# A decoder layer on eight cores: the normalised input stored by token shift, so that the SSM projection reads it consecutively

## The chip, the cores and the metric

One Trainium2 chip, all eight cores, one program on each; each core computes one prompt sequence and sixteen of the 128 sample sequences. The metric is the device time in microseconds of the slowest core.

## The reference

One layer of a hybrid decoder. Per core the tokens are 16 meta rows, 2048 prompt rows and 16 x 8 sample rows: 2192 tokens of 1024 channels.

```
x  = layer_norm(concat(meta, x_prompt)), layer_norm(x_sample)
proj = x @ w_in + b_in        # columns: u (1024) | glu (2 x 1024) | gate_a (1024) | gate_b (1024)
A: y = Re(C h) + D u, h a diagonal complex SSM over time; z = gelu(y); za = z * sigmoid(z @ w_glu + b); pa = za @ w_a_out
B: glu = c * sigmoid(g); causal depthwise conv (31 taps) -> layer_norm -> silu -> pb = cv @ w_b_out + b
mix = (sigmoid(gate_a) * pa + sigmoid(gate_b) * pb) @ w_o + b_o
x  = LN1(ALPHA * x + mix);  x = LN2(ALPHA * x + squared_relu_mlp(x))
```

It returns x for prompt and sample tokens, the last SSM states and the last 30 rows of the conv's input.

## The kernel before, in words

**Layout.** XB holds the normalised input in bf16: 128 partitions (a channel of a block) x 8 channel blocks (kc) x 2192 tokens in order of time. The tokens are cut in five tiles: four of 440 and a last one of 432, whose first 128 are the sample tokens (TOK0, NT_OF, lines 151 and 152). It lives in one allocation with ZT and MX, which take its place later.

**Entry.** The input comes in 18 pieces of 128 rows (the first has 16). VectorE takes moments and normalises; TensorE transposes a piece into two PSUM banks of four channel blocks each; ScalarE (`entry_tr`, line 1397) empties the first, VectorE (`entry_tr`, line 1667) the second, each with four instructions of 128 columns that apply gain and bias and write XB. Pieces of a tile are worked off while GLU of the tile before runs.

**Order of TensorE** (`pe_program`): GLU of tiles 0 and 1; u of tiles 0 and 1 (stage U0, 16 chunks); GLU of tiles 2, 3, 4; u of tiles 2 to 4 (U1, 32 chunks); conv (40 units); gate_b (stage GB, 40 units); the conv branch's output (BO, 40); gate_a (GA, 40); the SSM's output (64 chunks); its GLU (L1337), its output matrix; w_o and the MLP. `dense` (line 1144) is one unit of 128 output channels: eight matmuls of 440 (432) columns into one PSUM bank. GLU takes two banks a channel block, `ga_` and `gb_`; ScalarE writes sigmoid of gb_ to SG (line 1535), VectorE multiplies (`glu`, line 1848) into GL, SP stores GL to the scratch tensor gsc. For the last tile the sample part goes to GNEW and from there to GLUS. The gates are written by ScalarE (lines 1573 and 1581) to ga(t) and gb(t), which later VectorE instructions (lines 2039, 2066, 2070) read in order of time.

**u** (`u_chunk`, line 1162). The SSM works on steps of eight tokens, held as halves of four: partition 32 s + c of u's bank is channel c of the token at shift s of each four. So a chunk of 32 channels is made by four matmuls at four column groups of the array (32 columns each, tile_position (0, 32 s)), and group s reads every fourth token from t0 + s on:

```
for s in range(4):
    ins = MM(PS[32 * s:32 * s + 32, b, qq * n:(qq + 1) * n],
             lhsT=wmat("in", q // 16)[:, kc, 32 * (q % 16):32 * (q % 16) + 32],
             rhs=XB[:, kc, t0 + s:t1:4], ...
```

In U0 n is 220 and a chunk has two such channel groups (64 matmuls); in U1 n is 328 and it has one (32 matmuls). Both have 1024 matmuls. ScalarE and VectorE empty the chunks in turn.

**What else sets the order around it.** PSUM banks are handed out in one written-out order (`bank_plan`, line 239): six in a ring, each with a wait for the one six places earlier. Between the chunks of U0, `pre_b` builds the SSM's input weights in eight steps, of which steps 3 to 7 fall in U0: ScalarE pads products into WPE (line 1417), TensorE transposes them (line 1116), ScalarE evacuates to WTE (line 1440), SP stores to winsc; GpSimd (lines 1035 to 1037) and VectorE (line 1795) form the products of the next step once ScalarE has read theirs. SP's program is one list: the stores of u (`us_store`), then the first load of winsc into WA (line 820). `ssm_in` (line 1178) makes the SSM's input of a tile in four parts, each with a load of 1 MB into the one buffer WA; tile 0's parts lie in GLU of tiles 2 and 3, tile 1's in U1 behind chunks 2, 8, 14 and 20. Emptying tile t's part (lines 1483 and 1874) waits for the scan of tile t-1 (G_SCAN), which reads the same buffer XH. A scan is four run steps, here on VectorE (`run_step`, line 1878; tile 0's in GLU of tile 3, tile 1's behind chunks 22, 24, 26 and 28 of U1), and then `scan_carry` (line 986) on GpSimd, which takes some 45 us a tile. Line 1394 and line 1395 are ScalarE's helper, 1635 VectorE's.

The conv (`conv`, line 1201) also uses four column groups of 32, with consecutive operands of 440 columns (last tile: 16 runs of 8 from line 1218, and 304 from line 1220). Its inputs X4 are loaded from gsc; that of channel block 0 on SP once tile 1's last SSM input has been made, and the later ones from ScalarE's queue.

## Time and profile before

| | |
|---|---|
| time, median of 3 runs | 1648.31 us (1648.23 to 1651.04) |
| span of the profiled execution (its slowest core, from first to last instruction) | 1644.6 us |
| spans of the eight cores | 1628.4 to 1644.6 us |
| TensorE busy | 1346.3 us, 82% |
| VectorE busy | 892.2 us, 54% |
| ScalarE busy | 468.8 us, 29% |
| GpSimd busy | 375.7 us, 23% |
| moved by DMA | 164.80 MB, mean 100 GB/s |

The profiled execution's own time is given as its span. Busy times are a mean over stages with different limits, so the profile is read by stretches: which engine is full in one, and what ended its waits. In rows of the timeline "x192" says how many like instructions follow one another, the second number is the time from the first's start to the last's end, and the bracket is the idle time before them with the one who ended it. In tables by line the mean is one instruction's own duration; matmuls overlap, so their pitch is read from starts.

### The profile page before, as it was taken

How to read it: one execution, taken by the hardware profiler on the slowest of the kernel's cores; microseconds unless marked ns; L12 is line 12 of the kernel's file. 1: busy time of each engine (PE TensorE's matmuls, PEld its weight loads, DVE VectorE, ACT ScalarE, POOL GpSimd, SP SyncE). 2: the span in 40 equal slices, each digit the busy share in tenths (PEclk: the TensorE clock that was granted, in tenths of full speed). 3: DMA queues.
4: the chain of work that ended last, by engine and by line, in shares of the span. 5: the costliest groups of instructions: out<-in, count | busy, mean ns of one | idle time of the engine just before them, and what ended most of it. 6: DMA issues, size and time to landing. Idle time of an engine off the chain costs nothing.

```text
span 1644.6 us, 29309 instructions; the slowest of 8 cores (1628.4 to 1644.6 us)
## 1 busy us (share of the span) xinstructions
PE 1346.3 (82%) x11094; PEld 728.2 (44%) x11094; DVE 892.2 (54%) x1552; ACT 468.8 (29%) x829; POOL 375.7 (23%) x369
## 2 busy tenths in 40 slices
PE   3659988797455587968895999889899999999995
PEld 2326644355233343434454555354444544544442
DVE  5775358127849356865100369886633233234886
ACT  2326342112132345621343420022300401401322
POOL 4314101804700818800720000000000000000434
PEclk9779999999678698979997999999999999999998
DMA  8724551576898452105558423400222112112112
GB/s 179 171 77 116 129 156 40 115 200 159 199 206 211 101 126 54 45 23 138 168 159 231 96 58 134 106 4 23 52 52 44 34 26 52 27 26 52 78 65 77
DMA packets 58822, 164.80 MB, mean 100 GB/s; under 512 B 14623, under 2 KB 31199, under 8 KB 50333
## 3 DMA queue, kind: packets, MB, share of 16 engines
q1 hardware_dynamic: 44461, 102.73, 20.7%
q0 software_dynamic: 6160, 41.44, 14.2%
q10 hardware_dynamic: 8064, 18.77, 5.4%
q8 instruction: 91, 1.49, 0.4%
q14 instruction: 46, 0.38, 0.1%
HBM read 162.56 MB, written 38.72 MB: 122 GB/s over the span
## 4 chain that ended last, share of the span: by engine, by line
PE 54%; DVE 22%; DMA 9%; issue 7%; ACT 3%; POOL 3%; ACTq 1%; DVEq 1%; SPq 0%; POOLq 0%
PE PS L1148 24%; PE PS L1158 16%; PE PS L1172 5%; PE PS L1337 4%; DMA X<-sgsc 2%; DMA XJ<-usc 2%; DMA WSL<-winsc 2%; DVE XH L1635 1%; DVE XH L1893 1%; DVE SCR L1890 1%; DVE SCR L1635 1%; DMA W<-wall 1%; DVE CSE L1827 1%; DVE G L1929 1%; DVE LN L1953 1%
## 5 line engine op out<-in xcount | busy, mean ns | idle before, releaser
L1158 PE MATMUL PS<-WSL,H 128*128 128x512 bf16 x1088 | 241.5, 379 | 9.0 <-DVE H L2078 9.0
L1395 ACT ACTIVATE H<-PS,VECS 128x432 bf16<-128x432 f32 (+1 forms) x160 | 98.4, 622 | 311.8 <-PE PS L1148 311.8
L958 POOL DMA_DIRECT2D WSL<-wall x26 | 14.6, 561 | 743.3 <-PE PS L1158 312.6
L1148 PE MATMUL PS<-XB,WSL 128*128 128x440 bf16 (+1 forms) x800 | 163.0, 363 | 21.1 <-DMA W<-wall 8.2
L1158 PEld LDWEIGHTS PS<-WSL,H 128*128 128x128 bf16 x1088 | 106.0, 98 | 138.3 <-issue 11.0
L2152 DVE TENSOR_TENSOR R<-PS,R 128x512 f32<-128x512 f32 x136 | 94.0, 691 | 124.1 <-PE PS L1158 124.1
L2078 DVE TENSOR_TENSOR H<-H 128x432 bf16<-128x432 bf16 (+1 forms) x160 | 69.9, 446 | 127.7 <-ACT H L1395 127.0
L1172 PE MATMUL PS<-XB,WSL 128*32 128x220 bf16 (+1 forms) x2048 | 128.5, 423 | 9.4 <-ACT XH L1394 9.0
L1148 PE MATMUL PS<-X,WSL 128*128 128x432 bf16 (+1 forms) x640 | 122.9, 354 | 5.6 <-DVE X L2134 5.6
L1220 PE MATMUL PS<-X,WSL 128*32 128x440 bf16 (+1 forms) x1280 | 82.1, 406 | 53.7 <-DMA X<-sgsc 32.6
L1148 PEld LDWEIGHTS PS<-XB,WSL 128*128 128x128 bf16 x800 | 79.8, 101 | 98.0 <-issue 35.2
L1148 PE MATMUL PS<-X,WS 128*128 128x432 bf16 (+1 forms) x640 | 119.6, 347 | 0.0
L1148 PE MATMUL PS<-XB,W 128*128 128x440 bf16 (+1 forms) x480 | 103.1, 370 | 9.2 <-DVE GL L1860 9.2
L1172 PEld LDWEIGHTS PS<-XB,WSL 128*32 128x32 bf16 x2048 | 74.1, 114 | 57.8 <-issue 18.1
L1148 PEld LDWEIGHTS PS<-X,WSL 128*128 128x128 bf16 x640 | 63.3, 99 | 63.7 <-issue 10.6
L1148 PEld LDWEIGHTS PS<-X,WS 128*128 128x128 bf16 x640 | 62.6, 98 | 55.0
L1220 PEld LDWEIGHTS PS<-X,WSL 128*32 128x32 bf16 x1280 | 46.1, 113 | 78.4 <-issue 68.2
L1148 PEld LDWEIGHTS PS<-XB,W 128*128 128x128 bf16 x480 | 49.4, 104 | 56.4 <-issue 21.1
L1148 PE MATMUL PS<-CVN,WSL 128*128 128x440 bf16 (+1 forms) x320 | 64.1, 361 | 12.4 <-ACT CVN L1395 12.0
L1395 ACT ACTIVATE G<-PS,VECS 128x440 bf16<-128x440 f32 (+1 forms) x80 | 48.6, 627 | 59.9 <-PE PS L1148 59.7
L1158 PE MATMUL PS<-WSL,MX 128*128 128x512 bf16 x272 | 64.3, 378 | 0.0
L967 POOL TENSOR_TENSOR XH<-XH,SCR 128x320 f32<-128x320 f32 (+3 forms) x60 | 61.4, 1024 | 8.6
(213 smaller groups left out, 2029.8 us busy)
## 6 DMA issues: line engine op xcount, KB each, us to landing
WSL<-wall POOLq DMA_DIRECT2D x26, 1024.0 KB, 10.7
X<-gsc ACTq DMA_DIRECT2D x24, 523.0 KB, 15.6
WSL<-winsc SPq DMA_DIRECT2D x12, 1024.0 KB, 9.1
WA<-winsc SPq DMA_DIRECT2D x8, 1024.0 KB, 7.0
XS<-xp SPq DMA_DIRECT2D x15, 512.0 KB, 10.5
R<-xp SPq DMA_DIRECT2D x15, 512.0 KB, 5.4
yp<-R SPq DMA_DIRECT2D x15, 512.0 KB, 2.6
WS<-wall POOLq DMA_DIRECT2D x5, 1024.0 KB, 9.1
```

Source lines behind the costliest of these rows:

```text
L967: step(POOL.tensor_tensor(out=x, in0=x, in1=m2[:, :, ::-1, :], op=ALU.add))
L1148: ins = MM(PS[:, b, 0:nt], lhsT=wm[:, kc, o4 * 128:(o4 + 1) * 128], rhs=rhs[:, kc, :], start=(kc == 0), stop=(kc == 7))
L1158: ins = MM(PS[:, b, :], lhsT=cols(act, 128 * r, 128)[:, kc, :], rhs=wm[:, kc, :], start=(kc == 0 and bias is None), stop=(kc == 7))
L1172: ins = MM(PS[32 * s:32 * s + 32, b, qq * n:(qq + 1) * n], lhsT=wmat("in", q // 16)[:, kc, 32 * (q % 16):32 * (q % 16) + 32], rhs=XB[:, kc ...
L1220: ins = MM(PS[op, b, ns:nt], lhsT=lhsT, rhs=xv[:, jj, TOK0[t] + 4 * g:TOK0[t] + 4 * g + npr], start=(g == 0 and t < LAST), stop=(g == 7), ...
L1337: ins = MM(PS[:, b, 0:NT_OF[t]].rearrange("p (t k) -> p t k", t=TC), lhsT=wm[:, kc, 128 * (oc % 4):128 * (oc % 4) + 128], rhs=zt(t)[:, kc] ...
L1395: return ACT.activation(out=out, in_=in_, func=func, bias=bias, scale=scale)
L1635: dv(TTm(out=out, in0=a, in1=b, op=op))
L1827: ins = TTm(out=dst[sl, :, :, gm, :], in0=p0[sl], in1=p1[sl], op=ALU.add if ri == 0 else ALU.subtract)
L1890: TTm(out=m1, in0=x[:, :, :, :, l - 1], in1=same(ARP, ns), op=ALU.mult)
L2078: TTm(out=h, in0=h, in1=h, op=ALU.mult).then_inc(*D_HD.inc(q, k))
L2152: TTm(out=half(r, h), in0=PS[:, BANK["f2", q, 2 * r + h], :], in1=half(r, h), op=ALU.add).then_inc(*D_F2.inc(q, 2 * r + h))
```

## The change

XB's tokens are stored by shift: channel block kc keeps four runs of 548 tokens (NHTOT), run s holding the tokens s, s + 4, s + 8 and so on. The pieces of the entry are written so: each instruction reads its bank with a step of four and writes four runs. u's moving operand becomes consecutive. GLU and the gates read a tile as four runs of 110 (108) tokens, so their banks hold the tokens by shift; ScalarE and VectorE read those banks in order and write GL, GNEW, ga and gb in order of time, that is with a step of four elements. SG stays by shift. Weights, PSUM's order, waits and DMAs are as before.

```
+    def by_shift(t):
+        return view(XB, TOK0[t] // 4, [(NTOT, NCH), (NHTOT, 4), (1, NT_OF[t] // 4)])
+    def shifts(bank, t):
+        return PS[:, bank, 0:NT_OF[t]].rearrange("p (s h) -> p s h", s=4)
+    def in_order(ap):
+        return ap.rearrange("p (h s) -> p s h", s=4)
+    def xb_piece(kc, c0, rows):
+        return view(XB, kc * NTOT + c0 // 4, [(NHTOT, 4), (1, rows // 4)])
...
+        def dense_xb(key, wm, o4, t):
+            b = bank(key)
+            x = by_shift(t)
+            for kc in range(8):
+                ins = MM(shifts(b, t), lhsT=wm[:, kc, o4 * 128:(o4 + 1) * 128], rhs=x[:, kc], start=(kc == 0), stop=(kc == 7))
+            return ins
...
-                                 rhs=XB[:, kc, t0 + s:t1:4], start=(kc == 0 and qq == 0), stop=(kc == 7),
+                                 rhs=view(XB, kc * NTOT + s * NHTOT + t0 // 4, [(1, n)]), start=(kc == 0 and qq == 0), stop=(kc == 7),
...
-                dense(("ga_", t, k), wmat("in", 2 + k // 4), k % 4, x, NT_OF[t])
-                dense(("gb_", t, k), wmat("in", 4 + k // 4), k % 4, x, NT_OF[t]).then_inc(*P_GLU.inc(t, k))
+                dense_xb(("ga_", t, k), wmat("in", 2 + k // 4), k % 4, t)
+                dense_xb(("gb_", t, k), wmat("in", 4 + k // 4), k % 4, t).then_inc(*P_GLU.inc(t, k))
...
-            dense(("gb", 0, k), wm, oc % 4, tokens(XB, t), NT_OF[t]).then_inc(*P_GB.inc(0, k))
+            dense_xb(("gb", 0, k), wm, oc % 4, t).then_inc(*P_GB.inc(0, k))
...
-            dense(("ga", 0, k), wm, oc % 4, tokens(XB, t), NT_OF[t]).then_inc(*P_GA.inc(0, k))
+            dense_xb(("ga", 0, k), wm, oc % 4, t).then_inc(*P_GA.inc(0, k))
...
-                ins = act(XB[:, kc, c0:c0 + rows], PS[:, b, kc * 128:kc * 128 + rows], AF.Identity, V("ln_in_b", kc),
+                ins = act(xb_piece(kc, c0, rows), in_order(PS[:, b, kc * 128:kc * 128 + rows]), AF.Identity, V("ln_in_b", kc),
...
-            act(gb(t)[:, oc, :], PS[:, BANK["gb", 0, k], 0:NT_OF[t]], AF.Sigmoid, V("b_in", 32 + oc)).then_inc(*A_GB.inc(0, k))
+            act(in_order(gb(t)[:, oc, :]), shifts(BANK["gb", 0, k], t), AF.Sigmoid, V("b_in", 32 + oc)).then_inc(*A_GB.inc(0, k))
...
-            act(ga(t)[:, oc, :], PS[:, BANK["ga", 0, k], 0:NT_OF[t]], AF.Sigmoid, V("b_in", 24 + oc)).then_inc(*A_GA.inc(0, k))
+            act(in_order(ga(t)[:, oc, :]), shifts(BANK["ga", 0, k], t), AF.Sigmoid, V("b_in", 24 + oc)).then_inc(*A_GA.inc(0, k))
...
-                ins = DVE.tensor_scalar(out=XB[:, kc, c0:c0 + rows], in0=PS[:, b, k4 * 128:k4 * 128 + rows],
+                ins = DVE.tensor_scalar(out=xb_piece(kc, c0, rows), in0=in_order(PS[:, b, k4 * 128:k4 * 128 + rows]),
...
+            a = shifts(BANK["ga_", t, c], t)
+            g = SG[:, c % 2, 0:NT_OF[t]].rearrange("p (s h) -> p s h", s=4)
...
-                dv(DVE.scalar_tensor_tensor(out=GNEW[:, c, :], in0=PS[:, bA, 0:128], scalar=V("b_in", 8 + c),
-                                            in1=SG[:, c % 2, 0:128], op0=ALU.add, op1=ALU.mult))
+                dv(DVE.scalar_tensor_tensor(out=in_order(GNEW[:, c, :]), in0=a[:, :, 0:32], scalar=V("b_in", 8 + c),
+                                            in1=g[:, :, 0:32], op0=ALU.add, op1=ALU.mult))
...
-            DVE.scalar_tensor_tensor(out=GL[:, c, 0:npr], in0=PS[:, bA, ns:nt], scalar=V("b_in", 8 + c),
-                                     in1=SG[:, c % 2, ns:nt], op0=ALU.add, op1=ALU.mult).then_inc(*D_GLU.inc(t, c))
+            DVE.scalar_tensor_tensor(out=in_order(GL[:, c, 0:npr]), in0=a[:, :, ns // 4:], scalar=V("b_in", 8 + c),
+                                     in1=g[:, :, ns // 4:], op0=ALU.add, op1=ALU.mult).then_inc(*D_GLU.inc(t, c))
```

## Rows read from the trace of the kernel before

**Rows 1.** The two dies: median span, granted TensorE clock.

```profile
die 0 (median of its cores): 1639.5 us, clock 0.921
die 1 (median of its cores): 1635.3 us, clock 0.926
```

**Rows 2.** The page's chain that ended last: share of the span by engine.

```profile
PE 54%; DVE 22%; DMA 9%; issue 7%; ACT 3%; POOL 3%; ACTq 1%; DVEq 1%; SPq 0%; POOLq 0%
```

**Rows 3.** First u stage: us, busy (instructions) by engine, PEclk, DMA share, GB/s.

```profile
139.00:197.00 58.00, 56.35 (x1101) 39.28 (x1101) 19.85 (x30) 29.39 (x48) 16.09 (x14) 1.00 0.41 108
```

**Rows 4.** TensorE in order of time, u (L1172), SSM input, conv (L1220): start, us, what.

```profile
154.88 9.68 PE L1172 MATMUL PS<-XB,WSL 128*32 128x220 bf16 x192
164.49 1.07 PE L1116 MATMUL PS<-IDB,WPE 128*128 128x128 bf16 x16
...
324.83 4.88 PE L1172 MATMUL PS<-XB,WSL 128*32 128x328 bf16 x64 [8.99 <-ACT XH L1394]
...
330.65 14.25 PE L1172 MATMUL PS<-XB,WSL 128*32 128x328 bf16 x192
344.83 1.08 PE L1196 MATMUL PS<-U,WA 128*128 128x55 bf16 x32
...
360.01 1.06 PE L1196 MATMUL PS<-U,WA 128*128 128x55 bf16 x32
...
386.64 4.70 PE L1220 MATMUL PS<-X,WSL 128*32 128x440 bf16 x96
...
394.00 0.25 PE L1218 MATMUL PS<-X,WSL 128*32 128x128 bf16 x4
...
394.19 0.25 PE L1218 MATMUL PS<-X,WSL 128*32 128x128 bf16 x4
```

**Rows 5.** ScalarE and GpSimd in order of time in the first u stage.

```profile
151.08 2.56 ACT L1394 ACTIVATE WPE<-TA 64x512 bf16<-64x512 f32 x4
152.48 1.06 POOL L1035 TENSOR_TENSOR TA<-BBR,PW 128x512 f32<-128x512 f32 x1 [4.12 <-ACT WPE L1394]
...
154.59 1.94 ACT L1394 ACTIVATE WTE<-PS 128x1024 bf16<-128x1024 bf16 x2 [0.96 <-PE PS L1116]
154.70 1.57 POOL L1037 TENSOR_TENSOR TA<-TA,TB 128x512 f32<-128x512 f32 x1
```

**Rows 6.** The chain that ended last, in order of time: start, us, what.

```profile
199.56 8.48 DMA WA<-winsc
...
221.42 7.00 DMA WA<-winsc
...
906.93 61.75 PE PS L1337 x320
968.67 31.23 PE PS L1148 x168
```

**Rows 7.** VectorE in order of time in the second u stage.

```profile
324.16 0.62 DVE L1874 COPY XH<-PS 128x440 f32<-128x440 f32 x1 [21.01 <-POOL HCAR L1006]
...
364.23 1.54 DVE L1890 TENSOR_TENSOR SCR<-XH,ARP 128x704 f32<-128x704 f32 x1
...
371.36 1.52 DVE L1890 TENSOR_TENSOR SCR<-XH,ARP 128x704 f32<-128x704 f32 x1
```

**Rows 8.** Groups of instructions by line and form: busy us, mean ns, idle before.

```profile
L1395 ACT ACTIVATE G<-PS,VECS 128x440 bf16<-128x440 f32 x64 | 39.3, 628 | 53.2 <-PE PS L1148 53.1
...
L1860 DVE SCALAR_TENSOR_TENSOR GL<-PS,VECS,SG 128x440 bf16<-128x440 f32 x32 | 21.4, 673 | 51.2 <-ACT SG L1395 49.6 <-DVE XH L1893 0.7 <-DVE AI2P L1764 0.2
...
L1893 DVE TENSOR_TENSOR XH<-XH,SCR 128x704 f32<-128x704 f32 x12 | 17.7, 1476 | 1.3
L1890 DVE TENSOR_TENSOR SCR<-XH,ARP 128x704 f32<-128x704 f32 x12 | 17.5, 1455 | 0.6 <-DVE KWE L1843 0.3
...
L1874 DVE COPY XH<-PS 128x440 f32<-128x440 f32 x16 | 9.9, 616 | 37.6 <-POOL HCAR L1006 21.0 <-PE PS L1196 15.6 <-DVE CSE L1827 1.0
L2066 DVE TENSOR_TENSOR LNA<-PS,G 128x440 f32<-128x440 f32 x16 | 9.8, 613 | 1.6 <-PE PS L1148 0.6
```

More of the change, by code:

```diff
@@ L1266, in pe_program @@
         for t in range(NTI):
-            x = tokens(XB, t)
             PE.wait_ge(*A_TR.at(PIECES[t][-1]))
@@ L1848, in glu @@
         def glu(t, c):
-            nt = NT_OF[t]
             ns, npr = new_tokens(t)
-            bA = BANK["ga_", t, c]
+            a = shifts(BANK["ga_", t, c], t)
+            g = SG[:, c % 2, 0:NT_OF[t]].rearrange("p (s h) -> p s h", s=4)
             DVE.wait_ge(*A_SG.at(t, c))
```

## The prediction

> **What bounds the kernel now.** I read the two dies first, then the chain of work that ended last, then busy time by stretches, then TensorE in order of time in the stages that the diff touches. The dies lie close together and at nearly one clock [rows 1], so this execution can be read as it stands; its span is 1644.6 us, 3.7 us under the median of 1648.3 us, and I carry these 3.7 us to the end. TensorE holds 54% of the chain and VectorE 22% [rows 2]: no one engine bounds the whole, so each stage has to be read for itself. The diff changes u's matmuls, in two stages: tiles 0 and 1 (139 to 197 us) and tiles 2 to 4 (295 to 394 us), with the GLU of tiles 2 to 4 between them. In the first TensorE is busy 56.35 of 58 us, at a granted clock of 1.00 [rows 3].
>
> **What u's stride costs.** All matmuls compared here are four column groups of 32 at a time, with a weight load each. u with 220 columns: 192 start in 9.61 us (from 154.88 to the next group at 164.49), 50.1 ns each; with 328 columns 192 in 14.18 us, 73.9 ns each [rows 4]. So 108 more columns cost 23.8 ns: 0.22 ns a column, times four groups 0.88 ns, and nothing is left that doesn't grow with the columns (220 x 0.22 = 48.5 of 50.1 ns). It is therefore not the weight load, nor an issue limit. The conv matmuls beside it have the same form with a consecutive operand of 440 columns: 96 take 4.70 us, less one matmul's own 0.35 us 45.8 ns from start to start, 0.42 ns a column for four groups [rows 4]. 0.42 ns is a column at 2.4 GHz, so conv's clock is the upper level, and u's first stage had it too [rows 3]. The stride of four halves u's rate. For small matmuls conv's last tile shows how close starts can come: eight (four of 128 columns, four of 304) in 0.19 us, 24.4 ns each [rows 4].
>
> After the change I take 24.4 ns for 220 columns (0.42 x 220 / 4 = 23.1 lies under what is shown) and 35 ns for 328 (0.42 x 328 / 4 = 34.5). TensorE loses 1024 x (50.1 - 24.4) = 26.3 us in the first u stage and 1024 x (73.9 - 35) = 39.8 us in the second: 66 us. About half of it comes out at the end, as follows.
>
> **First u stage.** A chunk is 64 matmuls: 3.2 us now, 1.56 us then. Between chunks stand five blocks that build the SSM's input weights: ScalarE pads (2.56 us), TensorE transposes (1.0 us), ScalarE evacuates (1.94 us), GpSimd forms the next products from 152.48 to 156.27, and VectorE its own beside them [rows 5]. A block comes every 7.9 us now. Walked through with chunks of 1.56 us, TensorE waits for the pads before each of the five (1.9, 2.2, 0.7, 1.8, 0.7 us) and a block comes about every 6.5 us. The last transposes start near 171 us, not 186, and three more chunks follow. In sum: 26.3 us of matmuls less, the waits of now gone (58 - 56.35 = 1.7), 7.3 us of new ones: **-20.7 us**. ScalarE's own 29.4 us here [rows 3] are the floor, so at most -25; if the blocks come only 1 us sooner than now, -15. What follows is moved whole, since the next thing, the load of the SSM weights on SP, stands behind u's last store (issued at 199.56, and landing 8.48 us later [rows 6]); the weights' stores had landed before.
>
> **Second u stage.** In coordinates of before, GpSimd's scan of tile 0 ends at 324, when VectorE and ScalarE may empty the banks of tile 1's SSM input (VectorE waited 21.0 us for it [rows 7]). TensorE ran out of banks and stood 8.99 us [rows 4]. The scan's end isn't moved by faster chunks (its start hangs on the GLU stages), so the seven chunks before it win nothing and the wait grows to about 16 us. From 324.8 on, 14 chunks of 1.12 us stand for 14 of 2.36 us: -17.3 us for TensorE. But between them lie three loads into one weight buffer; with 7 to 8.5 us each [rows 6], and the matmuls that release it, they come every 9 us, and the chunks now take 6.7 us. I take 2 us for that, and 3 us more for a clock that may have fallen over the long wait (half rate on two chunks and an SSM input): **-12.2 us** for the start of VectorE's run steps, 352 for 364.23. Between -10 and -16. From there VectorE sets the pace: four steps of 7.1 us, each followed by two evacuations [rows 7]. Their spacing stays, the remaining chunks win nothing, and conv's fourth bank waits for VectorE as it did. The scan of tile 1, the stores of u and the setup of the output weights hang on the same end, so the later chain moves as a whole. conv's first input is loaded after the last of those SSM matmuls (360.01, conv starts at 386.64 [rows 4]): it had 25 us and would have some 20. I charge nothing, and up to 5 us in the range.
>
> **What the change adds.** (a) GLU and gate matmuls, 1280 of them, read four runs of 110, not one of 440. The nearest row is the matmul that reads eight runs of 55: 61.75 us / 320 = 193.0 ns, against 31.23 / 168 = 185.9 ns for consecutive ones [rows 6], 1.0 ns for each of seven breaks. Three breaks are 3.0 ns, 3.9 us in all; two thirds lie where TensorE sets the end: **+2.6 us**. From 0 to 3.9. (b) VectorE and ScalarE read the transposes' banks with a step of four floats. VectorE's L2066 reads its bank with a step of 55 floats in 613 ns, L1874 reads one in order in 616 ns [rows 8]: free, 0. These are the path on which GLU waits for its tile; if they were a third longer (0.13 us on some 140 of them), I would expect a third of that at the end, 6 us. (c) GLU, its new rows and the gates write bf16 elements 8 bytes apart: 40 + 8 on VectorE, 80 on ScalarE. No row shows such a write. Floats written 20 bytes apart (L1893, 1476 ns) cost as much as the step of the same size that writes in order (L1890, 1455 ns) [rows 8]. The upper bound is that such an instruction takes twice its 0.67 us (0.63 us on ScalarE [rows 8]), the lower is nothing. I take 0, by the nearest row. ga's writes stay hidden even at twice 0.63 us, behind 8 x 186 ns = 1.49 us of TensorE. No DMA, wait or place in a queue is added or moved.
>
> **Sum.** 1644.6 - 20.7 - 12.2 + 2.6 = 1614.3, and 3.7 around it: **1618 us**.
>
> **Rivals.**
> 1. *The scattered writes cost double*: 40 x 0.67 us for GL on VectorE and 40 x 0.63 us for gb on ScalarE, 52 us. Half of it has a wait behind it, of which half again is met by slack in the loads: +13 us, 1631. For it: L1860 is slower than other sources of 440 (673 ns against 613 [rows 8]), so it isn't limited as they are. Chance 0.10.
> 2. *The blocks between the chunks bind harder*: the pads come no sooner than 7 us apart, or the second stage's loads at once collide with stores. Then -12 and -8, 1631. Chance 0.05.
> 3. *The stride isn't the cause*, u stays at 50 and 74 ns and only the breaks are paid: 1648.3 + 2.6 = 1651. Against it: conv's rows at half the price. Chance 0.04.
> The Trainium skill, SBUF — State Buffer, section Door 1: The DMA port swizzle, says in its note on cachelines that a line has 16 bytes, and that bf16 may be stepped by up to eight elements at full speed as two hits a line suffice; a step of four would then be free. On that page's figure the result would be this third rival's 1651; the trace disagrees with it, 0.88 against 0.42 ns a column.
> 4. *Slower*: a bf16 element alone in its word is read, merged and written back, and the instruction takes three times as long. Its place is GLU on VectorE, and gb on ScalarE, between conv and the branch. 40 x 1.34 = 54 us on VectorE, two thirds of it with TensorE waiting, 36; 40 x 1.26 = 50 us on ScalarE, half of it, 25. 1618 + 61 = 1679. It decides from +0.7 us an instruction on, where 40 x 0.7 x (2/3 + 1/2) = 33 us have used up the gain. Against it: no write in the profile costs so much. Chance 0.06.
>
> **Numbers.** The forecast has 0.75. It alone reaches from 1606 (-25, -16, +0 and a little less) to 1628 (-15, -10, +3.9 and 1 to 2 of clock or load). With rivals 1 and 2 the range is **1606 to 1636**; it leaves out rivals 3 and 4. A measurement of this kernel tells about 0.2%, 3.3 us. Faster 0.90 (forecast, 1, 2), same 0.04 (rival 3), slower 0.06 (rival 4).
>
> **What would show it.** u's 220-column group should start every 24 to 25 ns, its 328-column group every 34 to 36; new waits for ScalarE's WPE between the chunks, some 7 us in all; the u stage 21 us shorter; the wait for ScalarE's XH, 9 us now, at about 16; the first run step of U1 33 us earlier than 364.23, the GLU matmuls at 189 ns, SG, GL and XB as long as now. Wrong is the forecast if u's pitch stays (3), if GL or G is over 1.2 us (1, 4), or if the 33 us are there when conv starts and gone by its end: then something in conv that I took to move along, a load of X, stood still.

## The result and the profile after

The changed kernel takes 1642.28 us (median of 20 runs), the kernel before in the same comparison 1651.88: the ratio is 0.9938, 95% interval 0.9921 to 0.9955. That is some 10 us faster, where 30 were forecast, and the time lies above the forecast's range. The profiled execution ran 1643.05 us with a span of 1642.0. (Some executions of every kernel here, up to 9% longer, are disturbed ones: the medians hold them, the ratios leave them out.)

The dies, then the chain that ended last by engine, then the first u stage by the view of busy time in stretches (as in [rows 1 to 3]):

```profile
die 0 (median of its cores): 1629.3 us, clock 0.911
die 1 (median of its cores): 1634.7 us, clock 0.910
```

```profile
PE 51%; DVE 22%; DMA 10%; issue 8%; ACT 4%; POOL 3%; ACTq 1%; DVEq 1%; SPq 0%; POOLq 0%
```

```profile
144.00:188.00 44.00, 33.42 (x1110) 29.22 (x1103) 22.29 (x32) 29.14 (x48) 15.71 (x14) 0.97 0.48 140
```

The stage lasts 44 us for 58, TensorE is busy 33.4 of them for 56.35, ScalarE does its 29 us as before. TensorE in order of time, against [rows 4]:

```profile
143.81 3.20 PE L1195 MATMUL PS<-XB,WSL 128*32 128x220 bf16 x128
149.08 1.05 PE L1131 MATMUL PS<-IDB,WPE 128*128 128x128 bf16 x16 [2.08 <-ACT WPE L1416]
...
177.36 3.47 PE L1195 MATMUL PS<-XB,WSL 128*32 128x220 bf16 x129
184.01 2.24 PE L1195 MATMUL PS<-XB,WSL 128*32 128x220 bf16 x63 [3.17 <-issue]
...
317.06 4.56 PE L1195 MATMUL PS<-XB,WSL 128*32 128x328 bf16 x64 [11.78 <-ACT XH L1416]
...
338.04 1.65 PE L1219 MATMUL PS<-U,WA 128*128 128x55 bf16 x32 [6.62 <-DMA WA<-winsc]
...
352.74 6.04 PE L1195 MATMUL PS<-XB,WSL 128*32 128x328 bf16 x126 [3.03 <-issue]
362.80 6.13 PE L1195 MATMUL PS<-XB,WSL 128*32 128x328 bf16 x126 [4.02 <-issue]
...
371.80 1.67 PE L1243 MATMUL PS<-X,WSL 128*32 128x440 bf16 x32
```

128 matmuls of 220 columns take 3.20 us, 25 ns each for 50.1; the waits for ScalarE's pads (WPE) are there. New in u is a kind of wait that the forecast did not have: "issue", in which no semaphore and no engine holds the matmul back. The one before the stage's last 63 matmuls is 3.17 us on this core and 2.84 to 6.19 us on the eight. The chain in order of time, for the two new waits:

```profile
180.83 3.17 issue
184.01 2.24 PE PS L1195 x63
...
322.71 14.87 DMA WA<-winsc
```

The groups by form, against [rows 8], show what the evacuations cost now:

```profile
L1417 ACT ACTIVATE G<-PS,VECS 128x440 bf16<-128x440 f32 x64 | 76.6, 1250 | 25.4 <-PE PS L1172 25.3
L1882 DVE SCALAR_TENSOR_TENSOR GL<-PS,VECS,SG 128x440 bf16<-128x440 f32 x32 | 37.9, 1197 | 49.4 <-ACT SG L1417 47.5 <-DVE XH L1915 0.7 <-DVE SM L1657 0.4
...
L1417 ACT ACTIVATE XB<-PS,VECS 128x128 bf16<-128x128 f32 x68 | 25.4, 459 | 21.7 <-PE PS L1116 21.7
L1695 DVE TENSOR_SCALAR XB<-PS,VECS 128x128 bf16<-128x128 f32 x68 | 22.8, 399 | 0.6 <-PE PS L1116 0.6
```

GL takes 1197 ns for 673, the gates 1250 for 628; XB, which is read from PSUM with a step of four floats and written consecutively within a run, is not dear (459 and 399 ns, before 463 and 398). What GL's 0.52 us do to VectorE in the first GLU stage shows in busy time by stretches; the first fence is before, the second after (DVE is the third busy time):

```profile
33.00:139.00 106.00, 71.27 (x360) 39.40 (x360) 70.85 (x174) 40.97 (x72) 27.14 (x16) 0.80 0.55 133
```

```profile
35.00:144.00 109.00, 72.21 (x367) 39.08 (x369) 76.05 (x174) 41.20 (x72) 26.75 (x16) 0.80 0.51 126
```

TensorE's work there is the same; VectorE has 5.2 us more for the same 174 instructions, and the stage is 3 us longer. The same engine brings in the next tile: by the view of waits TensorE's transposes wait 22.0 us in this stretch for the rows that VectorE normalises (XS), before 19.1; and in GLU of tiles 2 to 4 TensorE waits 14.9 us for VectorE (XS 9.0, GL 5.9), before 8.8 (7.1 and 1.7).

**Where the time went.** I followed the start of the same matmul, counted from the first, in each kernel, and took the median over the six of the eight cores whose matmul records are complete. Times in us; the columns after "before" are differences to it, those of the experiments are used further down.

| start of | before | changed | e1 | e2 | e4 | e6 | e7 | e9 |
|---|---|---|---|---|---|---|---|---|
| GLU, tile 1 | 85.3 | +4.0 | +1.2 | +4.5 | +2.2 | +1.0 | +0.1 | -0.4 |
| first u stage | 139.2 | +5.0 | +0.8 | +5.9 | +2.1 | +1.1 | +0.1 | -0.1 |
| GLU, tile 2 | 197.4 | -9.3 | -13.1 | +5.6 | -11.3 | -17.8 | -13.5 | -18.2 |
| GLU, tile 3 | 238.4 | -6.8 | -11.2 | +7.9 | -10.8 | -10.0 | -12.7 | -13.5 |
| second u stage | 294.7 | -3.1 | -12.2 | +10.5 | -12.1 | -9.2 | -13.5 | -15.3 |
| conv, 98th matmul | 392.3 | -11.5 | -23.3 | +9.3 | -21.9 | -21.1 | -22.7 | -24.2 |
| gate_b | 573.5 | -9.9 | -23.5 | +10.8 | -22.9 | -21.6 | -28.4 | -30.0 |
| gate_a | 771.1 | -9.8 | -23.8 | +13.1 | -25.4 | -22.1 | -30.5 | -31.7 |
| end | 1638.9 | -8.2 | -24.3 | +12.7 | -22.6 | -21.7 | -28.6 | -33.7 |

Each column is one execution, so 2 or 3 us of it are chance, and the execution of before was one of its faster ones. The changed kernel gains 14.3 us in the first u stage and 8.4 from the second's start to conv, loses 5.0 before the first (1.3 of it ahead of GLU) and 6.2 in GLU of tiles 2 to 4, and over the gates, with their doubled evacuations, the difference stays (-9.9 and -9.8).

The traced execution of before is not the right measure for every column. The record has the spans of all eight cores for each execution; over those that the ratios rest on, each comparison with its own executions of before, the median core changes so: e1 -28.5 us, e2 +10.4, e4 -28.0 (the kernel before at 1643.2 there); e5 -23.4, e6 -20.9, e7 -29.2, e9 -30.6 (1638.4 and 1638.3). The traced one of before has 1638.9, so the table understates what e1 and e4 gain by 4 to 5 us, and overstates e2's cost by some 2.

### The profile page after: what moved, and what is told of

It is laid out like the page before. It is cut to its first block, busy times and chain, and to the rows that moved or that the text cites. A ratio compares the mean times of both kernels' runs of the same rounds, so it can differ in the third digit from the quotient of the medians.

```text
span 1642.0 us, 29309 instructions; the slowest of 8 cores (1618.4 to 1642.0 us)
## 1 busy us (share of the span) xinstructions
PE 1296.5 (79%) x11094; PEld 706.6 (43%) x11094; DVE 907.5 (55%) x1552; ACT 514.4 (31%) x829; POOL 375.3 (23%) x369
## 3 DMA queue, kind: packets, MB, share of 16 engines
q1 hardware_dynamic: 44461, 102.73, 20.7%
q8 instruction: 91, 1.49, 0.4%
## 4 chain that ended last, share of the span: by engine, by line
PE 51%; DVE 22%; DMA 10%; issue 8%; ACT 4%; POOL 3%; ACTq 1%; DVEq 1%; SPq 0%; POOLq 0%
PE PS L1163 18%; PE PS L1181 16%; PE PS L1172 6%; PE PS L1359 4%; DMA X<-sgsc 2%; PE PS L1195 2%; DMA WSL<-winsc 2%; DMA XJ<-usc 2%; DVE CSE L1849 1%; DVE XH L1657 1%; DMA WA<-winsc 1%; DVE XH L1915 1%; DMA W<-wall 1%; DVE SCR L1912 1%; DVE SCR L1657 1%
## 5 line engine op out<-in xcount | busy, mean ns | idle before, releaser
L1172 PE MATMUL PS<-XB,WSL 128*128 128x440 bf16 (+1 forms) x800 | 166.1, 366 | 24.5 <-DMA W<-wall 8.2
L1172 PEld LDWEIGHTS PS<-XB,WSL 128*128 128x128 bf16 x800 | 79.2, 100 | 104.7 <-issue 41.6
L1172 PE MATMUL PS<-XB,W 128*128 128x440 bf16 (+1 forms) x480 | 105.8, 376 | 9.4 <-DVE GL L1882 9.4
L1417 ACT ACTIVATE G<-PS,VECS 128x440 bf16<-128x440 f32 (+1 forms) x80 | 94.5, 1246 | 27.3 <-PE PS L1172 27.2
L1195 PE MATMUL PS<-XB,WSL 128*32 128x220 bf16 (+1 forms) x2048 | 72.5, 300 | 26.1 <-issue 14.4
L1172 PEld LDWEIGHTS PS<-XB,W 128*128 128x128 bf16 x480 | 49.6, 104 | 59.4 <-issue 24.7
L1195 PEld LDWEIGHTS PS<-XB,WSL 128*32 128x32 bf16 x2048 | 55.1, 102 | 40.2 <-issue 29.2
L1882 DVE SCALAR_TENSOR_TENSOR GL<-PS,VECS,SG 128x440 bf16<-128x440 f32 (+1 forms) x40 | 45.1, 1136 | 49.4 <-ACT SG L1417 47.5
```

What stands on the lines that cost most here:

```text
L1172: ins = MM(shifts(b, t), lhsT=wm[:, kc, o4 * 128:(o4 + 1) * 128], rhs=x[:, kc], start=(kc == 0), stop=(kc == 7))
L1195: ins = MM(PS[32 * s:32 * s + 32, b, qq * n:(qq + 1) * n], lhsT=wmat("in", q // 16)[:, kc, 32 * (q % 16):32 * (q % 16) + 32], rhs=view(XB, ...
L1417: return ACT.activation(out=out, in_=in_, func=func, bias=bias, scale=scale)
L1882: DVE.scalar_tensor_tensor(out=in_order(GL[:, c, 0:npr]), in0=a[:, :, ns // 4:], scalar=V("b_in", 8 + c), in1=g[:, :, ns // 4:], op0=ALU.a ...
```

## The experiments

**e1: read by time, write consecutively.** The banks stay by shift, but they are read by token time (four runs interleaved, an inner step of 110 floats), so that the bf16 results are written one behind the other; the result is the same. The gates are edited as SG is.

```
-  act(SG[:, k % 2, 0:nt], PS[:, BANK["gb_", t, k], 0:nt], AF.Sigmoid, ...
+  act(steps(SG[:, k % 2, 0:nt]), by_time(shifts(BANK["gb_", t, k], t)), AF.Sigmoid, ...
-  out=in_order(GL[:, c, 0:npr]), in0=a[:, :, ns // 4:], in1=g[:, :, ns // 4:], ...
+  out=steps(GL[:, c, 0:npr]), in0=by_time(a[:, :, ns // 4:]), in1=steps(SG[:, c % 2, ns:ns + npr]), ...
```

Here `by_time` turns "p s h" into "p h s" and `steps` cuts a consecutive row into (h, 4).

> The changed kernel, but the sigmoid and the product of GLU and the gates' sigmoids read their banks by token time (inner step of 110 floats) and write SG, GL, GNEW, ga and gb consecutively. My theory: the doubled instructions (GL 673 to 1197 ns, G 628 to 1250 ns) come from bf16 results 8 bytes apart, and GL's are what made the GLU stages longer (G0's start to U0's start 105.2 us before, 109.1 us after; GLU of tiles 2 to 4 97.3 and 103.6 us). Then GL and G fall back to about 0.68 and 0.63 us, U0 starts near 139 to 141 us, and the kernel takes 9 to 12 us less than the changed one: 0.981 to 0.989 of before. Rival A: the GLU stages are longer because TensorE reads XB in four runs, or because of the entry's scattered XB writes; then GL and G are short again and the time stays at 0.993 to 0.995 of before. Rival B: the step is as dear on the reading side as on the writing side; GL stays at 1.2 us and the time at 0.994.

Measured: 1624.18 us against 1653.04, ratio 0.9813 (0.978 to 0.9847). The groups by form:

```profile
L1425 ACT ACTIVATE G<-PS,VECS 128x440 bf16<-128x440 f32 x64 | 39.2, 628 | 52.7 <-PE PS L1180 52.6
...
L1889 DVE SCALAR_TENSOR_TENSOR GL<-PS,VECS,SG 128x440 bf16<-128x440 f32 x32 | 21.4, 673 | 54.9 <-ACT SG L1425 53.2 <-DVE XH L1922 0.7 <-DVE SM L1665 0.4
```

Both are back at the nanosecond, so a step of 110 floats on the reading side is free and rival B falls; U0 starts at 140.0, and rival A falls. The gain over the changed kernel is larger than the 9 to 12 us expected: 16.1 us in the spans, 1.25% by the two ratios (some 20 us), of separate comparisons. Against before it is what I had forecast for the change itself (1618 / 1648.3 = 0.9816).

**e2: the scattered writes alone**, in the kernel before. GL and the gates are written in steps of four from banks in order of time, so tokens lie permuted in them.

```
-  out=GL[:, c, 0:npr], in0=PS[:, bA, ns:nt], ...
+  out=GL[:, c, 0:npr].rearrange("p (h s) -> p s h", s=4), in0=PS[:, bA, ns:nt].rearrange("p (s h) -> p s h", s=4), ...
```

> The kernel before, with nothing changed but the order in which GLU's product and the gates' sigmoids write their bf16 results: four elements apart, as in the changed kernel, from banks that are in order of time, so that tokens come to lie permuted within GL, ga and gb (the sample rows GNEW are written as before). The rest of the work is as before. My theory: GL 1.2 us, G 1.25 us; the two GLU stages lose 4 and 6 us as in the changed kernel, the gates nothing (gate_a hidden behind 1.49 us of TensorE, gate_b too: from its start to gate_a's fourth tile it cost 0.2 us after the change): 9 to 12 us more than before, 1.0055 to 1.0075. Rival A (the longer GLU stages come from something else in the change): 1.000 to 1.002. Rival B, my fourth rival's places: two thirds of GL's excess and half of gate_b's, 14 + 12 us: 1.016.

Measured: ratio 1.0069 (1.0038 to 1.0101), 12.7 us in the spans. The groups by form:

```profile
L1395 ACT ACTIVATE G<-PS,VECS 128x440 bf16<-128x440 f32 x64 | 76.1, 1248 | 23.9 <-PE PS L1148 23.8
L1860 DVE SCALAR_TENSOR_TENSOR GL<-PS,VECS,SG 128x440 bf16<-128x440 f32 x32 | 38.0, 1199 | 49.1 <-ACT SG L1395 47.3 <-DVE XH L1893 0.7 <-DVE SM L1635 0.4
```

The ratio is my theory's; Rival A's is excluded, and B's lies outside the interval. In the table 4.8 us are lost from GLU's start to the first u stage, 4.9 in GLU of tiles 2 to 4, and 2 to 3 about gate_b. So of 40 x 0.52 = 21 us of VectorE about 10 reach the end; of 80 x 0.62 = 50 us of ScalarE 2 or 3 at most.

**e3: the step in the bank.** The changed kernel, with the matmuls writing in order of time.

```
-  ins = MM(shifts(b, t), lhsT=...
+  ins = MM(in_order(PS[:, b, 0:NT_OF[t]]), lhsT=...
```

> The changed kernel, but GLU's and the gates' matmuls write their banks in order of token time, that is each run of 110 columns with a step of four floats, and ScalarE and VectorE read and write as in the kernel before. My theory: a matmul's write into the bank at such a step costs what a consecutive one does (ScalarE's and VectorE's reads of PSUM at a step were free), so eight of them still take 1.49 us, GL and G are 0.67 and 0.63 us, and the time is that of the first of these runs, 0.981 to 0.989 of before. Rival: the step in the bank halves the matmul's rate, 0.186 us more on each of 1280, 238 us in all of which nearly all is TensorE's own path: 1.12 to 1.15 of before. The Trainium skill, SBUF — State Buffer, section Door 1: The DMA port swizzle, says in its cacheline note that a non-contiguous pattern in PSUM slows matmuls significantly; by that rule it is the rival that comes.

Measured: 1771.71 us, ratio 1.0713 (1.0677 to 1.075). My theory fell. TensorE in order of time in the first GLU stage, e3 and then e1:

```profile
42.28 3.16 PE L1172 MATMUL PS<-XB,WSL 128*128 128x440 bf16 x8
45.24 3.16 PE L1172 MATMUL PS<-XB,W 128*128 128x440 bf16 x8
```

```profile
40.45 1.65 PE L1180 MATMUL PS<-XB,WSL 128*128 128x440 bf16 x8
41.94 1.65 PE L1180 MATMUL PS<-XB,W 128*128 128x440 bf16 x8
```

Eight start every 2.96 us for 1.49, 369 ns a matmul for 186, and the granted clock was 1.00 and 0.99: the rival's price for a matmul. Its total, 1.12 to 1.15, did not come. On all 1280 the price is 234 us; against e1, which differs from this kernel only in where the step lies, the time is 147.5 us longer (1771.71 - 1624.18). The rest fell where other engines set the pace: of 47 us in GLU of tiles 0 and 1 only 19.4 reach the start of the first u stage. The Trainium skill, SBUF — State Buffer, section Door 1: The DMA port swizzle, has this as a rule: non-contiguous patterns in PSUM slow matmuls; by that rule, the trace agrees. The engines that empty the bank don't pay for such a step, the matmul that fills it does, so the change has its permutation on the right side.

**e4: u's gain alone.** The kernel before; u reads other tokens, consecutive ones.

```
-  rhs=XB[:, kc, t0 + s:t1:4]
+  rhs=XB[:, kc, t0 + s * n:t0 + s * n + n]
```

> The kernel before, with nothing changed but which tokens u's matmuls read: a consecutive run of n from t0 + s n on in the place of every fourth one, so that u holds other tokens than the reference's; sizes, waits, stores and everything behind it are as before. It is u's gain by itself. My theory: u's matmuls start every 25 ns (220 columns) and 34 to 36 ns (328), the first stage is 14 us shorter and the second 8 us, as in the changed kernel, where it was not the change's costs that kept them from 20.7 and 12.2 but the supply of instructions and the load of WA; with the GLU stages as long as before the whole is 18 to 22 us less than before: 0.986 to 0.989. Rival A: the stages gain what I forecast, 33 us, and the changed kernel lost the rest to its own scattered writes: 0.979 to 0.981. Rival B: u's gain runs into a wait further on which the changed kernel's longer GLU stages had hidden: 0.990 to 0.995.

Measured: 1622.88 us, ratio 0.982 (0.9786 to 0.9854), 22.6 us in the spans. My theory's 0.986 to 0.989 lies above the interval, which holds Rival A's 0.979 to 0.981; B is excluded. But A's reason, that the stages gain the 33 us forecast, isn't there: in the table the first gains 13.4 and the second 9.8 us, as the theory had it (14 and 8). The time gained is A's, the stages are the theory's; between the stages' 23 us and the 28 by the median core stand the 4 us by which the traced execution of before is faster than those of this comparison, and where these lie isn't shown. e4 doesn't differ from e1: once the writes are consecutive, the rest of the change (four runs a matmul, the entry's writes) costs nothing that can be measured. e4 and e2 together, -22.6 + 12.7 = -9.9, make the changed kernel's -8.2 in the spans. By the ratios, 0.982 and 1.0069 make 0.989 where the changed kernel has 0.9938, some 8 us apart, about what the three intervals allow together. So it isn't shown that the two halves simply add; scattered writes may cost more where u is fast (16 to 20 us between e1 and the changed kernel) than where it is slow (10 to 13 in e2).

**e5: GLU alone by time**, the gates scattered as in the changed kernel (e1's edit without the gates').

> GLU's part of the first run alone: SG, GL and GNEW are read by token time and written consecutively, the two gates keep their scattered writes (1250 ns). The first run came out 16 us below the changed kernel in the spans (0.9813 against 0.9938 of before), more than my 9 to 12. My theory: the gates' writes cost nothing and GL's are the whole of it: 0.980 to 0.983 of before, and the gate_b stage as long as in the first run. Rival: a part of the 16 to 20 us was gate_b's, on ScalarE, which is then too late for the conv branch or the SSM input: 0.985 to 0.989.

Measured: 1627.23 us, ratio 0.9855 (0.9822 to 0.9887), spans 25.3 us under before where e1's are 24.3. The ratio leans to the rival (0.985 to 0.989), the spans to my theory (0.980 to 0.983), the median core to the rival again (-23.4 us for e1's -28.5), and its interval and e1's overlap: the gates cost between nothing and some 7 us, and this run can't say more.

**The "issue" waits.** e1 has one in every core at the same matmul, the last chunk of the first u stage. TensorE in order of time, core 0 of e1, and its busy time by stretches (the last three numbers are PEclk, DMA share, GB/s):

```profile
176.61 3.52 PE L1203 MATMUL PS<-XB,WSL 128*32 128x220 bf16 x129
184.68 3.12 PE L1203 MATMUL PS<-XB,WSL 128*32 128x220 bf16 x63 [4.54 <-issue]
```

```profile
176.00:181.00 5.00, 4.07 (x142) 3.54 (x140) 0.80 (x2) 3.17 (x6) 0.50 (x1) 1.00 0.70 94
181.00:185.00 4.00, 0.32 (x9) 0.32 (x12) 0.00 (x0) 0.01 (x1) 0.00 (x0) 0.81 1.01 237
185.00:190.00 5.00, 5.00 (x70) 3.33 (x59) 0.80 (x2) 0.00 (x0) 0.00 (x0) 0.50 0.34 116
```

No engine works from 181 to 184.7; the DMA engines are full; and afterwards the granted clock is 0.50, the 1.2 GHz level, so that the 63 matmuls start 49 ns apart, not 25. (On the eight cores the wait is 3.40 to 5.29 us; on core 5 the clock stayed up and the 63 take 1.69 us.) The page's queue "instruction" moves 91 packets of 16 KB in the whole run, 1.49 MB. In u, such waits lie 126 matmuls apart (the x126 rows above), as if one packet held that many with their weight loads. The trace of before had such waits too, in the conv, and the forecast passed over them. TensorE in order of time, before:

```profile
457.53 6.04 PE L1220 MATMUL PS<-X,WSL 128*32 128x440 bf16 x92 [2.67 <-issue]
```

**e6: the history load later.** e1, with one wait ahead of GpSimd's load of the conv history.

```
+  POOL.wait_ge(*P_GLU.at(2, 4))
   POOL.dma_start(out=GLUS[:], in_=sconv_fm...
```

> The first run's kernel (everything read by time, written consecutively), and GpSimd's load of the conv history into GLUS (1248 KB) waits for the fifth channel block of GLU of tile 2, some 15 us later. In the first run TensorE stood 4.5 us before the last chunk of the first u stage, on every core at the same matmul, with the DMA engines full (share 1.01 from 181 to 185 us), and restarted at half the clock. A 16 KB packet of the instruction queue started at 174.54 and the next only at 182.39, though some 126 matmuls with their weight loads, 3.2 us of u, empty one. My theory: u's new rate makes TensorE overtake its own instructions, whose packets wait behind the history load. Then the wait shrinks to under 1 us and the first u stage is 4 to 6 us shorter; 3 to 6 us reach the end: 0.978 to 0.980 of before. Rival A: the packet waits behind other transfers (u's stores, the SSM weights' stores) and the wait stays; 0.9813. Rival B: the history load lands later on something that needs it or collides there with the loads of WA, and the gain is given back.

Measured: ratio 0.9869 (0.9828 to 0.991), above my theory's 0.978 to 0.980. TensorE in order of time, core 0:

```profile
178.52 1.69 PE L1204 MATMUL PS<-XB,WSL 128*32 128x220 bf16 x63 [0.43 <-issue]
...
202.92 1.06 PE L1228 MATMUL PS<-U,WA 128*128 128x55 bf16 x32 [0.88 <-DMA WA<-winsc]
219.45 1.65 PE L1228 MATMUL PS<-U,WA 128*128 128x55 bf16 x32 [8.65 <-DMA WA<-winsc]
```

The wait falls from 4.5 to 0.43 us (at most 0.66 on any core, where e1 has 3.40 at least), the clock stays up (63 in 1.69 us, 27 ns), and the stage is 39.3 us for 44.3. That shows that the history load made the wait; that it made it by holding up the instructions' packets is how the packets' times read (in e1 one starts at 174.54, the next at 182.39), and nothing else was seen to be late; this part is argued. Then Rival B takes all of it back: issued near 205, the load delays WA, and TensorE stands 8.65 us.

**e7: the second conv input later.** e1; SP's second load of X4 moves from behind chunk 3 of the second u stage to behind the first one's.

```
-  if i == 3:
-      x4_load(1)
...
   x4_load(0)
+  x4_load(1)
```

> The first run's kernel, and the load of the conv's second input X4 (2 MB) is issued behind the first one's, not behind chunk 3 of the second u stage. It takes 2 MB out of the stretch in which WA is loaded (316 to 332 us). My theory: the SSM weights' load, 15 us in the changed kernel, and the instruction waits there (2.5 us at 325) shrink; the spacing of the SSM inputs 1 and 2, 10.7 us in the first run, falls to 8.5 or 9, and the load then is late or not for channel block 1 of conv (some 12 us after conv's start): between 0.978 and 0.982 of before. Rival: the load of the second input was hidden where it stood, and moved it delays u's stores, the first input or the conv: 0.983 or more.

Measured: 1618.68 us, ratio 0.9824 (0.979 to 0.9857), 28.6 us in the spans; the ratio lies between my range and the rival's, and the interval reaches into both. This load stands in SP's program, not in ScalarE's queue: of X4 only the blocks from 2 on are loaded there. SSM inputs 1 and 2 follow each other in 8.2 us (10.6 in e1), so WA was held up by that load; the first run step starts at 339.8 (347.4 in e1). conv's 98th matmul comes no earlier, but from conv's 98th matmul to gate_b 5.5 us are gained, which I did not follow further. The load is 2.7 MB by the profile's list of issues (4 x 523 and 4 x 155 KB), not 2. By the ratios it can't be told from e1.

**e9: both loads moved**, the history load now behind `P_GLU.at(2, 1)`.

> The first run's kernel with both loads moved: the conv's second input behind the first one's, as in the seventh run (4 us better than the first in the spans), and the history load behind GLU of tile 2's second channel block, not its fifth. In the sixth run the move to the fifth block took the 4.5 us wait away (first u stage 39.2 us for 44.3) but the load fell on 205 to 215 us, where TensorE then stood 8.65 us for the second SSM weights; the DMA engines are nearly empty some 15 us earlier (share 0.10 from 190 to 195 us). My theory: the u stage keeps its 5 us, the wait for WA stays under 2 us, and with the seventh run's gain it is 8 or 9 us better than the first in the spans, 0.974 to 0.979 of before. Rival: the history load now collides with the GL stores or the first WA load and costs as much as it saves: 0.980 to 0.983.

Measured: 1617.21 us (before 1653.76), ratio 0.9817 (0.9781 to 0.9854), 33.7 us in the spans. TensorE in order of time, core 6:

```profile
180.33 1.69 PE L1203 MATMUL PS<-XB,WSL 128*32 128x220 bf16 x63 [0.71 <-issue]
...
207.89 1.65 PE L1227 MATMUL PS<-U,WA 128*128 128x55 bf16 x32 [4.43 <-DMA WA<-winsc]
...
348.08 7.30 PE L1203 MATMUL PS<-XB,WSL 128*32 128x328 bf16 x126 [4.39 <-issue]
358.09 2.69 PE L1203 MATMUL PS<-XB,WSL 128*32 128x328 bf16 x72 [2.71 <-issue]
```

The u stage keeps its gain of over 4 us (40.0 us long); 2 to 3 of these are given back by the end of GLU, to WA among others (4.43 us here, where I expected under 2). Its profiled execution is the shortest of all, and in the spans it gains the 9 us on e1 that I expected; but the ratio misses my 0.974 to 0.979, lies in the rival's 0.980 to 0.983 and is not below e1's, and by the median core it gains only 2 us on e1 (-30.6 and -28.5). The second u stage still waits for its instructions.

**e8 and e10: how the step's price grows.** The kernel before with u's operand at other steps (other tokens): three and six, then two and eight.

```
-  rhs=XB[:, kc, t0 + s:t1:4]
+  rhs=XB[:, kc, s:s + 3 * n:3] if g == 0 else XB[:, kc, s:s + 6 * n:6]
```

> The kernel before, but u's moving operand steps by three tokens in the first u stage and by six in the second (other tokens than the reference's). It measures what a step costs: at a step of one the starts are 25 ns (220 columns) and 34 to 36 ns (328) apart, at four 50.1 and 73.9 ns. If every four-column-group matmul whose operand isn't consecutive runs at half rate, 50 ns at three, 74 ns at six. If the cost goes with the lines of memory that are touched, three takes a value between 25 and 50 ns, some 38, and six more than 74 ns, some 110.

> The kernel before, but u's moving operand steps by two tokens in the first u stage and by eight in the second (other tokens than the reference's). At three and six the starts are 38.6 ns (220 columns) and 109.9 ns (328) apart, at four 50.1 and 73.9: 0.70, 0.88 and 1.34 ns a column for four groups, about 0.22 ns for each token of the step. By that line a step of two costs nothing (0.44 against 0.42 ns, 24 to 25 ns) and one of eight 1.76 ns a column, 144 ns. Rival: the cost is there from two on, over 30 ns; or it stops growing once each element has a line of its own, at 110 ns for eight.

TensorE in order of time, first e8, then e10:

```profile
154.50 7.42 PE L1172 MATMUL PS<-XB,WSL 128*32 128x220 bf16 x192
161.85 1.07 PE L1116 MATMUL PS<-IDB,WPE 128*128 128x128 bf16 x16
...
325.78 21.10 PE L1172 MATMUL PS<-XB,WSL 128*32 128x328 bf16 x192
346.81 1.08 PE L1196 MATMUL PS<-U,WA 128*128 128x55 bf16 x32
```

```profile
170.27 2.91 PE L1172 MATMUL PS<-XB,WSL 128*32 128x220 bf16 x107 [0.73 <-issue]
173.11 1.07 PE L1116 MATMUL PS<-IDB,WPE 128*128 128x128 bf16 x16
...
330.65 28.05 PE L1172 MATMUL PS<-XB,WSL 128*32 128x328 bf16 x192
358.63 1.08 PE L1196 MATMUL PS<-U,WA 128*128 128x55 bf16 x32
```

From a group's start to the next one's: 38.3 ns at three (7.35 us / 192), 109.5 at six, 145.7 at eight, and 26.5 at two for 25 consecutively, all at a granted clock of 1.00. These are what the expectations had from the lines touched (38 and 110) and from the line through three, four and six (24 to 25 and 144), the step of two a little dearer. So it is no half rate for whatever isn't consecutive: a step of two costs next to nothing, and from three on the price grows in proportion, 0.22 to 0.23 ns a token of the step for a column of all four groups.

**e11: the whole array.** The kernel before, with GLU's operand at a step of four and the gates' at eight (banks, GL and gates in another order).

```
+  x = tokens(XB, t).rearrange("p k (h s) -> p k s h", s=m)   # m = 4 in GLU, 8 in the gates
+  ins = MM(PS[:, b, 0:NT_OF[t]].rearrange("p (s h) -> p s h", s=m), lhsT=..., rhs=x[:, kc], ...
```

> The kernel before, but GLU's matmuls, which use the whole array and one moving operand, read XB with a step of four tokens, and the gates' with a step of eight, so that the banks' columns, and with them GL and the gates, are in another order than the reference's. Eight consecutive ones of 440 columns take 1.49 us. If the step costs per stream what it does in u (0.88 ns a column at four), eight take 3.1 us in GLU and 6.2 us in the gates. If it is a limit that the four column groups share, one stream alone has four times as much: free at four, and 0.44 against 0.42 ns at eight, 1.49 to 1.55 us. The Trainium skill, SBUF — State Buffer, section Door 1: The DMA port swizzle, has bf16 free up to a step of eight; by it both are free here.

TensorE in order of time:

```profile
43.22 3.29 PE L1157 MATMUL PS<-XB,W 128*128 128x440 bf16 x8
46.33 3.29 PE L1157 MATMUL PS<-XB,WSL 128*128 128x440 bf16 x8
```

3.11 us for eight, 389 ns a matmul, 0.88 ns a column, at a granted clock of 1.00; the gates' starts are 775 ns apart, 1.76 ns a column; the kernel takes 2060 us. So the limit is each stream's own, and the four column groups don't share it; what I expected second falls. In the gates the granted clock was at the lower level, 0.50 from 701 to 719 and from 1100 to 1200 us, though TensorE was busy throughout; e10 has the same price at a step of eight (1.78 ns a column) at 1.00, so at this step the clock makes no difference. The Trainium skill, SBUF — State Buffer, section Door 1: The DMA port swizzle, has bf16 free up to a step of eight. There the trace disagrees: at four and eight it has twice and four times the consecutive price.

**e12: other forms of scattered writes.** The kernel before: GL with a step of two, gb in pairs of adjacent elements eight bytes apart, ga one element each 16 bytes (tokens permuted).

> The kernel before, but the evacuations write their bf16 results in three other forms (tokens permuted within GL, ga and gb): GL on VectorE with a step of two elements, gb on ScalarE in pairs of adjacent elements, the pairs eight bytes apart, ga on ScalarE one element each 16 bytes. In order they take 673 and 628 ns, at a step of four 1197 and 1250. If what costs is a bf16 that doesn't fill its word of four bytes, GL takes 1.2 us at a step of two, ga 1.25 us, and gb in pairs 0.63 us. If it is the distance, GL is about 0.85 us at a step of two, ga dearer than 1.25 us, and the pairs somewhere between.

The groups by form, of ScalarE during gate_b, ScalarE during gate_a, and of GL:

```profile
L1395 ACT ACTIVATE G<-PS,VECS 128x440 bf16<-128x440 f32 x32 | 19.1, 628 | 17.7 <-PE PS L1148 17.6
...
L1395 ACT ACTIVATE G<-PS,VECS 128x440 bf16<-128x440 f32 x32 | 64.5, 2446 | 6.4 <-PE PS L1148 6.4
...
L1860 DVE SCALAR_TENSOR_TENSOR GL<-PS,VECS,SG 128x440 bf16<-128x440 f32 x32 | 22.4, 708 | 50.8 <-ACT SG L1395 49.0 <-DVE XH L1893 0.7 <-DVE SM L1635 0.4
```

Pairs 628 ns, one in 16 bytes 2446 (twice the 1250 of one in eight), a step of two 708. At a step of two and at one of eight the words are half filled just as at four, and the times differ, so half-filled words are not the cause. What fits all of them, though no run shows why, is the count of elements in each 16 bytes: eight (628) and four (628 in pairs, 708 on VectorE) run at the engine's pace, two take about double, one about four times. It is the ladder of e8 to e11 again, on the writing side.

## Why the prediction was wrong

**The step that failed is (c) of "What the change adds":** "I take 0, by the nearest row." The writes of bf16 eight bytes apart cost twice. The nearest row was one of floats 20 bytes apart, read and written by the same instruction; it was near in form and not in type or engine. The upper bound, twice, is what came (1.78 and 1.99 times), and rival 1, with a chance of 0.10, was what happened. Its price of 13 us is near what e2 measured alone (12.7 in the spans, 10.4 by the median core), partly by luck: it has a quarter of each engine's excess on the path, 7 us of VectorE's and 6 of ScalarE's, and e2 shows some 10 us, about half, of VectorE's 21 and 2 or 3 of ScalarE's.

**A second step fell short, the two u stages:** -14.3 and -8.4 us in the changed kernel for -20.7 and -12.2. That is near rival 2's -12 and -8, though not by its mechanism in the first stage: the blocks between the chunks came on time, and it was instructions that were late. The range took rivals 1 and 2 one at a time. Both together are 1618 + 13 + 13 = 1644, and the measured time is 1642; either alone, 1631, lies in the range.

**Point by point.** *u's pitch:* 25.0 ns and about 35 at the full clock; right, and with it that the stride is the cause (rival 3 is out, by e4 and the ladder). *First u stage, -20.7:* the changed kernel has -14.3. The blocks' waits for WPE came as worked out (e1's are 2.08, 2.08, 0.59, 2.08 and 0 us, 6.8 for 7.3). Missing is the instruction supply: on core 5 of the changed kernel four waits, 0.36, 0.67, 1.06 and 3.17 us, and the lower clock behind the last. With that out of the way (e6) the stage is 18.9 us shorter. In e1 the clock costs more: it was 0.89 from 150 to 165 us and 0.84 from 165 to 176, and 192 matmuls took 5.49 and 6.36 us there, 4.71 between. *Second u stage, -12.2:* -8.4 in the changed kernel, -11.1 in e1. The wait for XH stood at 11.8 us for 16 forecast, but e1's is 16.25: with the dear GLU work TensorE came to it later. WA's load took 14.87 us (7 to 8.5 forecast), which e7 ties to the load of X4 behind chunk 3, and there are "issue" waits of 1.69, 3.03, 4.02 and 0.37 us. How much each of them costs at the end isn't shown. *First run step, 33 us earlier:* core 5's is at 353.9, 10 earlier than [rows 7]; e1's core 0 at 347.4, 17 earlier; e7's and e9's at 339.8 and 340.1, 24 earlier. So even there the two stages gave less than 33. *(a) run breaks, +2.6:* nothing; 440 columns in four runs start every 186 ns as in one, so L1337's 193 ns come from something else. *(b) reading PSUM at a step:* free, as taken, and in e1 at 110 floats too. *Rival 2* was half there in the second stage as well: WA's load did collide, though with X4, not the stores. *Rival 4* (three times as long) didn't come, but on ScalarE one element in 16 bytes costs four times: at a step of eight tokens it might have been this rival that decided.

**Without the scattered writes**, e1's ratio is 0.9813 for a forecast of 0.9816 (1618 / 1648.3). That agreement is in part luck: the two stages gained 25.0 us in e1's trace and not 32.9, and the 2.6 us for the run breaks, which did not come, make up only a part of the difference. By the median core e1 gained 28.5 us, between the table's 24.3 and the ratio's 31.

**The sum as it should have been:** u alone 22.6 us in the spans, less 12.7 for the writes: 1648.3 - 9.9 = 1638, and 0.9938 x 1648.3 = 1638. By the ratios of e4 and e2 the same sum is 0.989 x 1648.3 = 1630, so this agreement rests on the one traced execution of before and is not worth its last digits.

## What to carry to other kernels

When a layout is permuted for one reader, look at where the permutation is undone: here it was free in the address pattern with which ScalarE and VectorE read PSUM, twice as dear in the one with which they write bf16, and twice as dear in the one with which a matmul writes its bank; the same edit with its loops exchanged (e1) is worth three times the change. A term for which the trace has no row of the same type and the same direction should be bounded by its dear end, or else the form that avoids it chosen. And where a stage of small matmuls gets twice as fast, ask what feeds the engine with instructions, and which large load lies across it.

## What the runs showed of the hardware

- A matmul's bf16 moving operand costs by its step, and every stream for itself: consecutive 0.42 ns a column (in u 0.46, at a step of two 0.48), three 0.70, four 0.88 to 0.91, six 1.34, eight 1.76 to 1.78; where both were measured (at four and eight), the same for four column groups at once and for the whole array. From three on that is 1.76 to 1.87 ns for each 16 bytes passed. All were taken at a granted clock of 1.00 but the whole array's at eight, which was 1.76 at 0.50.
- bf16 results of 440 elements: in order, or four in each 16 bytes, 628 ns on ScalarE and 673 to 708 on VectorE; two in each 1250 and 1197; one, 2446 on ScalarE. fp32 sources in PSUM at a step of four or 110 floats: no difference.
- A matmul of 440 columns that writes PSUM at a step of four floats: 369 ns for 186.
- Breaks in a moving operand's runs (110 columns each): none, 186 ns.
- Matmuls of 25 ns with a weight load each can run ahead of their own instructions: with the DMA engines full (share 1.01 on core 0 of e1) TensorE stood 3.40 to 5.29 us on the eight cores, 0.66 at most once the history load was moved, and on core 0 the granted clock was 0.50 in the 5 us that followed. That some 126 of them come in a 16 KB packet, and that it is this packet that waits, is read from the spacing of the waits and the times of the packets.
